# Which engine forms the low parts of the weights in three stretches of a two-block transformer kernel

## The edit

```diff
@@ -728,6 +728,8 @@
         def inward(j):
             found = {}
+            if n == TOK and j in (half, KF - 1):
+                self.low_on_pool, self.low_later = False, True
             self.project(w_in[0], w_in[1] + j, KD, 2 * P, n, lambda k: source(k, n), ready,
                          lambda t, bank, m: found.__setitem__(t, (bank, m)))
...
             gated(j, found)
             self.finish_split()
+            if n == TOK:
+                self.low_on_pool, self.low_later = True, False
@@ -1315,6 +1319,7 @@
             if c == 3:
                 scan = self.drain(scales)
+                self.low_on_pool = False
@@ -1644,9 +1649,7 @@
         self.finish_side()
-        self.low_on_pool = True
         self.odd_mixer(mods[1])
-        self.low_on_pool = False
```

## What the kernel has to compute

```python
def _swiglu(h, w_in, w_out):
    g, u = jnp.split(h @ w_in, 2, axis=-1)
    return (jax.nn.silu(g) * u) @ w_out

# odd mixer: rotary embedding on queries and keys, then attention with a sink
    q, k, v = jnp.split(nx @ w_qkv, [qdim, qdim + kvdim], axis=-1)
    q = _apply_rope(q.reshape(B_, T, C_HEADS, C_HEAD_DIM), cos, sin)
    k = _apply_rope(k.reshape(B_, T, C_KV_HEADS, C_HEAD_DIM), cos, sin)
...
    yx = _window_attention(q, k, v, kc, vc, sink) @ w_out

# mixer of the second block
        attn_x = latent_attention(q_nope_x, q_rope_x,
                                  jnp.concatenate([k_nope_c, k_nope_x], axis=1),
                                  jnp.concatenate([kr_c, k_rope_x], axis=1),
                                  jnp.concatenate([v_c, v_x], axis=1))
...
        mix_x = jnp.concatenate([attn_x, ssd_x], axis=-1) @ w_out[l]
```

## Where the time went without the edit

| | before |
|---|---|
| time, median of 3 | 2508.58 us |
| profiled execution, its own time | 2507.07 us |
| its span | 2505.3 us |
| TensorE matmul busy (x 13878) | 2385.0 us, 95% |
| VectorE busy | 1188.4 us, 47% |
| ScalarE busy | 967.9 us, 39% |
| GpSimd busy (x 203) | 692.4 us, 28% |
| TensorE busy in 1000 to 1500 us, feed-forward layers of 512 tokens | 498.96 us |
| TensorE busy in 1500 to 1700 us, with the odd mixer | 182.77 us |
| TensorE busy in 2000 to 2200 us, scan and latent attention | 175.61 us |

### One profiled run, no edit

The page is one execution under the profiler, slowest core; times in us unless marked ns, Lnnn a source line. Parts: engine busy times, 40 slices in busy tenths (PEclk is TensorE's granted clock), DMA queues, the critical chain, the costliest instruction groups (busy, mean ns, idle before and its releaser), DMA issues.

```text
span 2505.3 us, 33374 instructions
## 1 busy us (share of the span) xinstructions
PE 2385.0 (95%) x13878; PEld 1944.0 (78%) x13878; DVE 1188.4 (47%) x2006; ACT 967.9 (39%) x1495; POOL 692.4 (28%) x203
## 2 busy tenths in 40 slices
PE   7999999999899999999999999899999988998998
PEld 4878887887668788878888878478867866677997
DVE  4876713345657741113111117757754465614665
ACT  4221223444343222233222224744444645554543
POOL 0444442000003444333344434020003571240000
PEclk9999999999999999999999999999999999999999
DMA  7353425224453434243233244055553201125452
GB/s 300 134 187 124 184 93 185 101 102 152 169 207 154 165 137 140 66 149 142 76 109 106 70 161 144 1 186 182 175 214 106 88 1 52 68 85 219 153 195 91
DMA packets 53255, 336.49 MB, mean 134 GB/s; under 512 B 5744, under 2 KB 7792, under 8 KB 21104
## 3 DMA queue, kind: packets, MB, share of 16 engines
q1 hardware_dynamic: 53104, 334.35, 37.4%
HBM read 333.28 MB, written 1.05 MB: 133 GB/s over the span
## 4 chain that ended last, share of the span: by engine, by line
PE 79%; DVE 11%; ACT 4%; DMA 3%; issue 2%; POOL 1%; SPq 0%; DVEq 0%; ACTq 0%
PE bank L1717 77%; DVE acc L2273 2%; DMA raw<-ffn_in 1%; PE bank L1733 1%; DVE temp L2273 1%; ACT w_hi L2070 1%; DVE column L2585 1%; DMA raw<-ada_rows 1%; DVE w_lo L2285 1%; DVE temp L2572 1%; DMA first<-ada_rows 0%; DVE a_both L2358 0%; POOL w_lo L2749 0%; DVE l_q L2576 0%; ACT temp L2211 0%
## 5 line engine op out<-in xcount | busy, mean ns | idle before, releaser
L1717 PE MATMUL bank<-n_both,w_hi 128*128 128x512 f32 (+1 forms) x4208 | 1195.6, 367 | 19.2 <-DVE w_lo L2285 9.1
L2749 POOL TENSOR_TENSOR w_lo<-raw,w_hi 128x2048 fp32r<-128x2048 f32 (+4 forms) x159 | 638.6, 4020 | 1548.3 <-ACT w_hi L2070 1548.2
L1717 PEld LDWEIGHTS bank<-n_both,w_hi 128*128 128x128 f32 x4208 | 757.7, 190 | 158.1 <-issue 12.4
L1717 PE MATMUL bank<-n_both,w_lo 128*128 128x512 f32 (+1 forms) x2312 | 802.8, 347 | 0.0
L2070 ACT ACTIVATE w_hi<-raw 128x2048 fp32r<-128x2048 f32 (+3 forms) x251 | 419.6, 1674 | 407.0 <-PE bank L1717 293.1
L1717 PEld LDWEIGHTS bank<-n_both,w_lo 128*128 128x128 f32 x2312 | 439.6, 190 | 54.4
L1717 PE MATMUL bank<-a_both,w_hi 128*128 128x512 f32 (+1 forms) x1584 | 452.8, 368 | 0.0
L1717 PEld LDWEIGHTS bank<-a_both,w_hi 128*128 128x128 f32 x1584 | 285.5, 189 | 56.9 <-issue 8.4
L1717 PE MATMUL bank<-a_both,w_lo 128*128 128x512 f32 (+1 forms) x880 | 304.9, 347 | 0.0
L2285 DVE TENSOR_TENSOR w_lo<-raw,w_hi 128x2048 fp32r<-128x2048 f32 (+3 forms) x92 | 184.3, 2010 | 107.0 <-ACT w_hi L2070 107.0
L2273 DVE SCALAR_TENSOR_TENSOR h<-bank,mod,h 128x256 f32<-128x256 f32 x176 | 78.0, 480 | 306.0 <-PE bank L1717 305.1
(11 more groups left out here) (346 smaller groups left out, 2239.3 us busy)
## 6 DMA issues: line engine op xcount, KB each, us to landing
raw<-ffn_in SPq DMA_DIRECT2D x88, 1024.0 KB, 5.4
raw<-ada_rows SPq DMA_DIRECT2D x62, 1024.0 KB, 5.0
raw<-ffn_out SPq DMA_DIRECT2D x32, 768.0 KB, 4.3
raw<-up SPq DMA_DIRECT2D x22, 1024.0 KB, 4.8
raw<-ada_sums SPq DMA_DIRECT2D x20, 1024.0 KB, 4.9
raw<-ffn_out SPq DMA_DIRECT2D x32, 640.0 KB, 4.1
raw<-even_in SPq DMA_DIRECT2D x12, 1024.0 KB, 5.0
raw<-mod SPq DMA_DIRECT2D x8, 1024.0 KB, 5.0
```

Of the source, the lines that this page charges most:

```text
L1717: return pe.e.matmul(out, lhs, rhs, start=start, stop=stop, skip_group_check=True)
L2749: tt_(out, raw, hi.bitcast(F32), ALU.subtract).then_inc(*up("w_lo_pool", i))
```

## Timing with the edit

About level: a run takes 0.21% more time than it did.

The changed kernel takes 2513.69 us (median of 17 runs, 2508.86 to 2517.32), the kernel before 2508.47 us (median of 17). The ratio is 1.0021, with a 95% interval of 1.0014 to 1.0028: slower by about 5 us, small but clear. 2503 us was forecast.

The account below looks back on a forecast made before the run. TensorE was taken to bound the kernel, with matmuls filling 95% of the span. From 2508.6 us, 5 us for shorter waits and 0.5 us for the ends of the inward passes were taken off: about 2503 us, range 2494 to 2510 us.

Parts of the forecast that it names:

- the cost of VectorE's own low parts: VectorE's low parts put back roughly half of the stalls removed: 1 us per half-size chunk, 2 us per full one.
- 50 us were forecast: Low parts moved in odd mixer, second mixer and ends of inward passes give VectorE some 50 us of work.
- a TensorE that is 95% busy and leaves only gaps: Matmuls fill 95% of the span; only gaps can shrink, about 17 us (1500-1700 us) and 24 us (2000-2200 us).
- The stall behind GpSimd: A small VectorE tensor_tensor meeting GpSimd's running low part ends only with it: 2.12 us instead of 0.41 us.
- Half of three waits of TensorE: Waits before odd scores, behind softmax and behind keys total at most 10 us; half, 5 us, is taken as gain.
- 13 us were counted: About 13 us of stalls in the latent attention and about as much in the odd mixer's rotary steps.
- the booked 5.5 us: Whole gain: 5 us from TensorE's waits plus 0.5 us for the ends of the inward passes.
- The way to the other side: In-order VectorE's low part awaits its high part, delaying softmax and convolution; ten 1 us waits give 2518 us; slower 0.06.
- Its chances: Whole kernel: faster by over 0.3% 0.36, within 0.3% 0.58, slower 0.06.

## Looking back

### Why the prediction was wrong

**The main cause.** In the changed kernel VectorE waits, at the head of its in-order queue, for a high part that ScalarE is still making, while the maxima of a softmax stand ready behind it. This happens in six rounds of the latent attention. Moving only the eight low parts of that stretch to VectorE gave the whole loss (2513.2 us, ratio 1.0023, 1.0009 to 1.0036). The same low parts on the same engine, added behind the maxima, gave 2499.5 us (ratio 0.9977, 0.9968 to 0.9985), and a bare wait put back ahead of the maxima, with no work moved, raised that ratio by 0.0032 to 1.0009, which is 8 us. In the traces it lengthens the six intervals from the start of a high part to the first scaling of the softmax from 29.19 to 37.13 us, 7.9 us in sum, and brings three whole rounds, each from the start of one of these high parts to the next, to the changed kernel's length within 0.02 us.

**The step that failed.** It is the cost of VectorE's own low parts. They were booked at their duration, 1 or 2 us each, about half of the stalls that they do away with. The measured durations were 1.22 us for 1024 and 2.29 us for 2048 columns, near enough. The wait in front of them was put at nothing in the sum: about the length of the high part, 1.06 to 1.92 us, in every round where VectorE had other work ready. VectorE works without a gap from the maxima to the scaling in the rounds with 1024 columns, so the idle time ahead lengthens them in full. In ratios to the kernel before: the move with the low parts behind the maxima takes off 0.0023, the wait ahead of the maxima adds 0.0032, and having the low parts ahead of them as well adds 0.0012, which is not clear of the noise; together that is 1.0021. More work moved than was counted, too, 64 us of low parts to VectorE where 50 us were forecast, but the 25 low parts outside the latent attention made no difference (ratio 1.0007, 0.9994 to 1.0020, without the other eight).

**What TensorE is bound by.** The forecast began with a TensorE that is 95% busy and leaves only gaps. That held: in the feed-forward layers of 512 tokens, where some low parts also moved, the starts of TensorE's matmuls shift against the kernel before by less than 0.1 us from 1000 to 1490 us. It was left out that the latent attention, with TensorE 93% busy from 2100 to 2200 us, is in each round a chain of scores, maxima, exponentials, scaling and turning, through three engines, with VectorE on it.

**The stall behind GpSimd.** The step was that a small two-input VectorE instruction that meets a low part on GpSimd ends only with it. It was right: the longest second rotary multiplication fell from 4.79 to 0.42 us, with GpSimd idle. The Trainium skill's page "SBUF — State Buffer", section "Who interferes with whom", states that a VectorE instruction with two SBUF inputs contends with a GpSimd instruction that reads SBUF; it calls the shared ports an exclusive lock, and has the order of issue decide who blocks. The traces agree, with 2.05 us for an instruction of 0.41 us that started 0.6 us into a 2.38 us low part.

**What that stall was worth.** Half of three waits of TensorE was booked as gain: 1.9 us before the odd mixer's scores, 5.1 us behind the softmax and 3.2 us behind keys in the latent attention. In the changed kernel they measured 1.9, 5.6 and 2.9 us. For the two in the latent attention the step was right all the same, and the wait ahead of the maxima hid it: with the same low parts behind the maxima they fell to 2.1 and 2.4 us, and the kernel gained 5.8 us (ratio 0.9977), against no gain with these low parts on GpSimd and the others moved (ratio 1.0007). That this lies so near to the booked 5.5 us is in part luck, since the half was a guess. For the odd mixer the step was wrong. There four rotary steps had been stalled for over 4 us each, 17 us in all where 13 us were counted, and without them the wait of 1.9 us is the same. VectorE had caught up before the scores needed it: before, its last pair of rotary steps starts at 1553.40 us, and in the changed kernel it starts at 1552.20 us, where VectorE has waited 2.25 us for TensorE and the matmuls are 0.9 us earlier anyway.

**The way to the other side.** The forecast named nearly this mechanism as its strongest risk, ten waits of about 1 us and 2518 us, though with a high part that in turn waits for TensorE; none of the six high parts here shows a wait for TensorE directly in front of it. It left the risk out of the sum, and its range ended at 2510 us. Its chances do not fit that range: 0.2% slower falls in "within 0.3%", which had 0.58 and reaches to 2516 us. Six rounds longer by 0.2 to 1.8 us came true. The timelines of the kernel before held what was needed to price it: in each round the high part stands beside the maxima, and the new low part would be queued between them. The sum should have been made for one round instead of for the stretch.

**What stays open.** The six intervals of the changed kernel sum to 37.28 us against 32.02 us, 5.3 us more, and the kernel lost 5.2 us, but that they agree so closely is partly chance: in its trace TensorE falls back by 6.7 us in the latent attention. Of these, 2.6 us lie in the first round. There the granted clock from 2104 to 2107 us is 0.50, the lower of the two levels (1.2 GHz), where the kernel before has 1.00. The kernel with the wait ahead of the maxima and the low parts behind them has 1.00 there as well and loses just 0.3 us in that round, while its fifth round, with a stretch at the lower level of its own, is 1.6 us longer than the changed kernel's. Whether the low part ahead of the maxima makes the clock fall or it falls by chance is not shown. Nor is it shown why the kernel with the low parts behind the maxima gains about 5.8 us on the kernel before where its intervals give 2.8 us.

### What to carry to other kernels

Moving an instruction to a faster engine also moves its wait. Before the move, look at what stands next in the new engine's queue: if that is ready while the input of the moved instruction is still being made, the engine idles for the rest of the producer's time, whatever the instruction itself takes. Put the instruction behind the work that is ready; here that one reordering, of low parts behind the maxima of the softmax, turned 5 us of loss into 6 us of gain, with the same instructions on every engine.

### What the runs showed of the hardware

Two delays on one chain need not add. With the low parts on GpSimd, a wait of 1.22 us put into VectorE's queue ahead of a rotary step of 2.05 us, stalled by GpSimd, cut that step to 0.80 us and left the time from the high part to the scaling at 5.01 us. With the low parts late on VectorE and GpSimd idle, the same wait moved it by 5.76 - 4.44 = 1.32 us. GpSimd takes 4645 ns in the mean for the 128x2048 subtraction of a low part and VectorE 2288 ns, so GpSimd takes 2.03 times as long.
